# Reordering side work of a hybrid mixing layer: squares, row factors, layer norm, Fourier tiles and the output product

### Which function is being tuned?

```python
h = rms_norm(x, pre_g)
p = einsum('bsd,de->bse', h, w_in)             # 1024 -> 2560
u_a, v_a, g_a, z_b, g_b = split(p)             # 512 columns each
a = spatial_gating(gelu(u_a), gelu(v_a), w_s, b_s, ln_g, ln_b) * silu(g_a)
    # gelu(u) * (W_s layer_norm(gelu(v)) + b_s), W_s 128x128 per head, chunks of 128 tokens
b = fourier_mix(z_b, w_f, b_f) * silu(g_b)
    # Re FFT over sequence and 128 group channels, then a 128x128 product per group
y = einsum('bse,ed->bsd', concatenate([a, b]), w_out)
out = x + rms_norm(y, post_g)
```

### What does the change do?

- `steps`: two of the four squares of a block are made half a block earlier, with the loads of their rows (`xl`) ahead in the same way.
- The GpSimd part of the row factors becomes a step of its own, `rp`, placed behind the third v group; the spreading product `rb` stays a step apart. In the fourth block of a sequence `rb` and the scaling `h` move from position 8 to position 5 of the block's list, and the load of the next transposed x from 15 to 9.
- The layer norm takes the statistics of two row tiles, and then normalises both.
- The five Fourier tiles have one projection group between each two of them, and three behind the last.
- The output product makes the left 512 columns of a chunk with all 8 weight rows, then the right 512; squares follow each half. The sum of squares is added up in another order.
- For the last sequence chunk 14 is stored by SyncE before chunk 15 is finished, and the last half chunk is stored by ScalarE's queue instead of GpSimd's.

```diff
--- before.py
+++ after.py
@@ -112,10 +112,13 @@
     after = {i + 1: [("WZ", i)] for i in range(8)}
     for i, t in ((2, ("x", 8)), (3, ("x", 9)), (5, ("x", 10)), (6, ("x", 11)), (8, ("rb", 2))):
         after[i] = after[i] + [t]
+    after[7] = after[7] + [("rp", 2)]
     for i in range(4):
         after.setdefault(8 + i, []).append(("h", 8 + i))
     yield from run(mixed, after)
     yield from z(0) + z(1)
+    yield from some("x", 12, 13)
+    yield from some("xl", 14, 15)
     yield ("const", 0)
     yield from four("gate", 0) + four("gate", 1)
     for b in range(NB):
@@ -128,9 +131,12 @@
             m = n + 1
             at = {4: [("fold", n)]}
             if m < N:
-                at[0] = [("x", 4 * m), ("x", 4 * m + 1), ("xl", 4 * m + 2), ("xl", 4 * m + 3)]
-                at[5] = [("x", 4 * m + 2), ("x", 4 * m + 3)]
-            loads = [("xt", m + 1), ("xl", 4 * m + 4), ("xl", 4 * m + 5)] if m + 1 < N else []
+                at[0] = [("x", 4 * m + 2), ("x", 4 * m + 3)]
+                at[2] = [("rp", m)]
+            if m + 1 < N:
+                at[0] += some("xl", 4 * m + 4, 4 * m + 5)
+                at[8] = some("x", 4 * m + 4, 4 * m + 5) + some("xl", 4 * m + 6, 4 * m + 7)
+            loads = [("xt", m + 1)] if m + 1 < N else []
             if blk < 3:
                 tasks = v + u + gb + z(n) + ga
                 at[10] = [("rb", m)]
@@ -148,17 +154,18 @@
                 yield ("fold", n)
                 del at[4]
                 tasks = v + u[0:3] + z(n) + [("zN", b)] + u[3:4]
-                tasks += t[0] + gb[0:1] + t[1] + gb[1:3] + t[2] + gb[3:4] + t[3] + ga[0:1] + t[4] + ga[1:3] + [("B", 16 * b + g) for g in range(4)] + ga[3:4] + gate
+                tasks += t[0] + gb[0:1] + t[1] + gb[1:2] + t[2] + gb[2:3] + t[3] + gb[3:4] + t[4] + ga[0:3] + [("B", 16 * b + g) for g in range(4)] + ga[3:4] + gate
                 if m < N:
-                    at[3] = at.pop(5)
-                    at[8] = [("rb", m)] + four("h", m)
-                    at[15] = loads
+                    at[5] = [("rb", m)] + four("h", m)
+                    at[9] = loads
                 at[18] = [("xr", 16 * b + p) for p in range(5)]
             yield from run(tasks, at)
         yield ("xr", 16 * b + 5)
         for p in range(16):
+            if p == 15 and b == NB - 1:
+                yield ("wb", 16 * b + 14)
             yield ("wf", 16 * b + p)
-            if p >= 1:
+            if p >= 1 and (p < 15 or b < NB - 1):
                 yield ("wb", 16 * b + p - 1)
                 if p + 5 < 16:
                     yield ("xr", 16 * b + p + 5)
@@ -329,7 +336,7 @@
         ld_wo = [sem(f"ld_wo{i}") for i in range(2)]
         ld_nyq = sem("ld_nyq")
         st_out = [sem(f"st_out{i}") for i in range(N_XR)]
-        st_last = sem("st_last")
+        st_last = [sem(f"st_last{i}") for i in range(3)]
 
         c_set, wsb_done, cst_done, wb_done, wi_done, wia_done, wz_done, wo_done, tz_done = (
             sem("c_set"), sem("wsb_done"), sem("cst_done"), sem("wb_done"), sem("wi_done"), sem("wia_done"), sem("wz_done"), sem("wo_done"), sem("tz_done"))
@@ -490,8 +497,10 @@
                         d._wait_ge(mm["gate"], 16 * b + 12 + 4 * (s - 4))
                     d.then_inc(ld_xr[s], 16)
             o = 16 * NB - 1
+            i = out_chunk(14)
+            h.dma_start(out=out_h[NB - 1, i * 128:(i + 1) * 128, :], in_=xr[14 % N_XR])._wait_ge(fin_done, o).then_inc(st_last[2], 16)
             i = out_chunk(15)
-            h.dma_start(out=out_h[NB - 1, i * 128:(i + 1) * 128, 0:512], in_=xr[15 % N_XR][:, 0:512])._wait_ge(fin_done, o + 1).then_inc(st_last, 16)
+            h.dma_start(out=out_h[NB - 1, i * 128:(i + 1) * 128, 0:512], in_=xr[15 % N_XR][:, 0:512])._wait_ge(fin_done, o + 1).then_inc(st_last[0], 16)
 
         @block.tensor
         def _(h):
@@ -668,13 +677,13 @@
                     bank_free(kind, o, 1)
                     c = out_chunk(i)
                     ts = slice(c * 128, (c + 1) * 128)
-                    for e in range(8):
-                        lhsT = gu[:, e, ts] if e < 4 else sgb[:, e - 4, ts]
-                        for dh in range(2):
+                    for dh in range(2):
+                        for e in range(8):
+                            lhsT = gu[:, e, ts] if e < 4 else sgb[:, e - 4, ts]
                             m = h.matmul(pM[bank[kind, o, dh]][:], lhsT=lhsT, rhs=wo[:, e, dh * 512:(dh + 1) * 512], start=e == 0, stop=e == 7)
                             if e == 0 and dh == 0 and i % 4 == 0:
                                 m._wait_ge(bo_done, 16 * b + i + 4)
-                    m.then_inc(mm["wf"], 1)
+                        m.then_inc(mm["wf"], 1)
                 elif kind == "const":
                     h.wait_ge(ld_wsT, 16)
                     for var in range(2):
@@ -730,7 +739,7 @@
                         h.wait_ge(mm["R"], 2)
                         h.wait_ge(wb_done, 4)
                     if b >= 1 and blk == 0 and e == 0:
-                        h.wait_ge(mm["wf"], 16 * b)
+                        h.wait_ge(mm["wf"], 32 * b)
                     h.activation(out=gu[:, e, blk * 512:(blk + 1) * 512], in_=pM[bank[kind, o, 0]][:], func=AF.Gelu
                                  )._wait_ge(mm["u"], o + 1).then_inc(gu_done, 1)
                 elif kind == "v":
@@ -776,20 +785,30 @@
                         if j >= 2:
                             h.wait_ge(sqy_done, j - 1)
                         if o >= 8 and dh == 0:
-                            h.wait_ge(sy_done, o - 7)
+                            h.wait_ge(ty_done, o - 7)
                         if o % 16 == 0 and dh == 0:
                             h.wait_ge(vn_done, 16 * (o // 16) + 16)
                         h.activation(out=gv[j % 2][:], in_=pM[bank[kind, o, dh]][:], func=AF.Square, scale=1.0 / 32.0, accum_out=col(SSY, 2, o, dh)
-                                     )._wait_ge(mm["wf"], o + 1).then_inc(sqy_done, 1)
+                                     )._wait_ge(mm["wf"], 2 * o + dh + 1).then_inc(sqy_done, 1)
+
+            o = 16 * NB - 1
+            s, i = 15 % N_XR, out_chunk(15)
+            h.dma_start(out=out_h[NB - 1, i * 128:(i + 1) * 128, 512:D], in_=xr[s][:, 512:D])._wait_ge(fin_done, o + 2).then_inc(st_last[1], 16)
 
         @block.vector
         def _(h):
             def layer_norm(o):
 
-                n, j = divmod(o, 4)
                 bns = stt[:, BNS + o % 8 * 6:BNS + o % 8 * 6 + 6]
                 h.bn_stats(out=bns, in_=gv[o % 2][:])._wait_ge(gv_done, o + 1).then_inc(bns_done, 1)
                 h.bn_aggr(out=stt[:, MV + o % 8 * 2:MV + o % 8 * 2 + 2], in_=bns)._wait_ge(bns_done, o + 1).then_inc(mv_done, 1)
+                if o % 2 == 1:
+                    normalise(o - 1)
+                    normalise(o)
+
+            def normalise(o):
+
+                n, j = divmod(o, 4)
                 if j == 0 and n >= 2:
                     h.wait_ge(mm["gate"], 4 * (n - 2) + 4)
                     if n >= 4 and n % 4 < 2:
@@ -966,7 +985,7 @@
                 if kind == "r":
                     h.tensor_tensor(out=stt[:, RX + 4 * o:RX + 4 * o + 4], in0=stt[:, TX + 4 * o:TX + 4 * o + 4], in1=c_mh.broadcast_to([128, 4]), op=ALU.pow
                                     )._wait_ge(sqs_done, o + 1).then_inc(r_done, 1)
-                elif kind == "rb" and o >= 2:
+                elif kind == "rp":
                     ss, tx, rx = (slice(c + 4 * (o % 2), c + 4 * (o % 2) + 4) for c in (SSX, TX, RX))
                     h.tensor_tensor(out=stt[:, tx], in0=stt[:, ss], in1=c_eps.broadcast_to([128, 4]), op=ALU.add
                                     )._wait_ge(sq_done, 4 * o + 4).then_inc(xe_done, 1)
@@ -990,22 +1009,22 @@
                 elif kind == "tz":
                     h.memset(T[:, :, :, 0:1], 0.0)._wait_ge(wo_done, 8).then_inc(tz_done, 1)
                 elif kind == "wf":
-                    h.tensor_tensor(out=col(SY, 1, o), in0=col(SSY, 2, o, 0), in1=col(SSY, 2, o, 1), op=ALU.add
-                                    )._wait_ge(sqy_done, 2 * o + 2).then_inc(sy_done, 1)
-                    h.tensor_tensor(out=col(TY, 1, o), in0=col(SY, 1, o), in1=c_eps, op=ALU.add)._wait_ge(sy_done, o + 1).then_inc(ty_done, 1)
+                    h.tensor_tensor(out=col(SY, 1, o), in0=col(SSY, 2, o, 0), in1=c_eps, op=ALU.add
+                                    )._wait_ge(sqy_done, 2 * o + 1).then_inc(sy_done, 1)
+                    h.wait_ge(sy_done, o + 1)
+                    h.tensor_tensor(out=col(TY, 1, o), in0=col(SY, 1, o), in1=col(SSY, 2, o, 1), op=ALU.add)._wait_ge(sqy_done, 2 * o + 2).then_inc(ty_done, 1)
                     if o >= 8:
                         h.wait_ge(fin_done, o - 7)
                     h.tensor_tensor(out=col(RY, 1, o), in0=col(TY, 1, o), in1=c_mh, op=ALU.pow)._wait_ge(ty_done, o + 1).then_inc(ry_done, 1)
                 elif kind == "wb":
                     b, p = divmod(o, 16)
                     s, i = p % N_XR, out_chunk(p)
```

(9 more changed lines are left out.)

### What did one profiled run look like?

One profiled execution on the slowest core, in us unless ns is written; L12 is line 12 of the kernel. 1 busy time (PEld: TensorE's weight loads), 2 busy tenths in 40 slices (PEclk: granted clock), 3 DMA queues, 4 the chain that ended last, 5 costly groups with the idle time before them and its releaser, 6 DMA issues.

```text
span 882.5 us, 13277 instructions; the slowest of 8 cores (877.5 to 882.5 us)
## 1 busy us (share of the span) xinstructions
PE 830.1 (94%) x4336; PEld 419.0 (47%) x4336; DVE 574.8 (65%) x857; ACT 378.6 (43%) x761; POOL 258.7 (29%) x515
## 2 busy tenths in 40 slices
PE   4989898789999999989999999989999999999993
PEld 1445554354444554554444554554444554554441
DVE  1566464569886636659887556568886554558884
ACT  3344237442336446452336456443335545432331
POOL 0014203113443333212444224222344323312343
PEclk9899899899999999999999999999999999999997
DMA  8857447427784641608695533608496434004584
GB/s 262 268 191 254 164 134 201 136 58 229 239 296 134 191 139 53 191 9 279 195 270 204 172 100 111 187 6 286 155 290 224 144 94 145 1 1 143 171 266 184
DMA packets 44130, 149.51 MB, mean 169 GB/s; under 512 B 5440, under 2 KB 5728, under 8 KB 43936
## 3 DMA queue, kind: packets, MB, share of 16 engines
q1 hardware_dynamic: 34912, 115.37, 43.7%
q0 software_dynamic: 9152, 33.30, 9.5%
HBM read 115.06 MB, written 33.55 MB: 168 GB/s over the span
## 4 chain that ended last, share of the span: by engine, by line
PE 78%; issue 6%; DVE 5%; DMA 4%; POOL 3%; ACT 1%; SPq 1%; DVEq 0%; ACTq 0%; POOLq 0%
PE p_M L513 31%; PE p_M L674 25%; PE p_M L512 10%; PE p_M L593 5%; DMA s_T<-w_out 2%; PE p_M L657 2%; DMA s_E<-identf 1%; PE p_M L610 1%; DVE s_T L929 1%; PE p_M L568 1%; DVE s_T L928 1%; PE p_M L636 1%; PE p_M L545 1%; POOL s_stt L973 1%; POOL s_stt L984 1%
## 5 line engine op out<-in xcount | busy, mean ns | idle before, releaser
L513 PE MATMUL p_M<-s_H,s_wi 128*128 128x512 bf16 x1536 | 353.7, 385 | 1.4 <-DVE s_H L854 1.4
L513 PEld LDWEIGHTS p_M<-s_H,s_wi 128*128 128x128 bf16 x1536 | 150.5, 99 | 184.9 <-issue 10.0
L989 POOL TENSOR_TENSOR s_gu<-s_gu,s_sga 128x512 bf16<-128x512 bf16 x64 | 75.2, 1175 | 245.0 <-ACT s_sga L749 245.0
L782 ACT ACTIVATE s_gv<-p_M 128x512 f32<-128x512 f32 x128 | 75.3, 593 | 156.1 <-PE p_M L674 156.1
L674 PE MATMUL p_M<-s_wo,s_sgb 128*128 128x512 bf16 x512 | 120.9, 379 | 0.0
L674 PE MATMUL p_M<-s_wo,s_gu 128*128 128x512 bf16 x512 | 120.9, 379 | 0.0
L512 PE MATMUL p_M<-s_wi,s_H 128*128 128x512 bf16 x512 | 115.1, 383 | 6.0 <-ACT s_sga L749 4.9
L946 DVE TENSOR_TENSOR s_zt<-p_M,s_postg 128x512 f32<-128x512 f32 x128 | 82.4, 686 | 38.8 <-ACT s_gv L782 37.2
L854 DVE TENSOR_TENSOR s_H<-s_xt,p_M 128x1024 bf16<-128x1024 f32 x64 | 73.9, 1219 | 48.8 <-PE p_M L568 43.4
L884 DVE SCALAR_TENSOR_TENSOR p_M<-p_M,s_cols,s_cst 128x512 f32<-128x512 f32 x64 | 48.1, 751 | 70.8 <-PE p_M L610 70.7
L512 PEld LDWEIGHTS p_M<-s_wi,s_H 128*128 128x128 bf16 x512 | 49.8, 98 | 65.5 <-issue 8.8
(11 more groups left out here) (99 smaller groups left out, 874.3 us busy)
## 6 DMA issues: line engine op xcount, KB each, us to landing
s_xt<-xT SPq DMA_DIRECT2D x64, 512.0 KB, 7.0
s_xs<-x SPq DMA_DIRECT2D x56, 512.0 KB, 7.9
s_he<-x SPq DMA_DIRECT2D x24, 512.0 KB, 6.2
s_ho<-x SPq DMA_DIRECT2D x24, 512.0 KB, 5.8
out<-s_he POOLq DMA_DIRECT2D x24, 512.0 KB, 3.6
out<-s_ho POOLq DMA_DIRECT2D x23, 512.0 KB, 5.2
s_vn<-x SPq DMA_DIRECT2D x16, 512.0 KB, 6.1
out<-s_vn POOLq DMA_DIRECT2D x16, 512.0 KB, 5.2
```

Of the source, the lines that this page charges most:

```text
L513: return h.matmul(pm[:].rearrange("p (a c) -> p a c", a=2), lhsT=wi[:, k, c0 + 128 * j:c0 + 128 * (j + 1)], rhs=halves(Hn[:, k, :]), start ...
L782: h.activation(out=gv[j % 2][:], in_=pM[bank[kind, o, dh]][:], func=AF.Square, scale=1.0 / 32.0, accum_out=col(SSY, 2, o, dh))._wait_ge(mm ...
L989: h.tensor_tensor(out=gus, in0=gus, in1=sga[o % 2][:], op=ALU.mult)._wait_ge(sga_done, o + 1).then_inc(gm_done, 1)
```

### How fast was the old version?

| | |
|---|---|
| median of 3 runs | 885.45 us (883.07 to 897.77) |
| profiled execution | 884.04 us, span of its slowest core 882.5 us |
| spans of the 8 cores | 877.5 to 882.5 us |
| TensorE busy | 830.1 us, 94% |
| VectorE busy | 574.8 us, 65% |
| ScalarE busy | 378.6 us, 43% |
| GpSimd busy | 258.7 us, 29% |
| granted TensorE clock | 0.979 over the span; 0.92 from 100 to 150 us, 0.93 from 150 to 200 us, 1.00 from 200 to 350 us |
| last matmul of the output product | ends at 868.9 us |

### What was predicted before the run?

TensorE, busy 94% of the span, was taken as the bound, leaving only its idle time and the tail to win. Terms -4.5 + 5.4 - 2.9 - 2 - 2.5 = -6.5 us on 885.45 gave 878.5 us, range 867 to 885.

### Did it help?

The edit cost 1.1% of the run time.

The changed kernel took 893.84 us against 884.06 us before, each the median of 20 runs; the ratio is 1.0106, 95% interval 1.0094 to 1.0118: about 9 us slower. The forecast was 878.5 us. (Some executions of each kernel ran with a lower TensorE clock on a die, 0.80 to 0.82 in the two of the changed kernel; the ratio leaves them out.)

What follows compares the result with a forecast made beforehand.

Steps and rivals of the forecast that it cites:

- The longer waits: Last block of three sequences: product asked for earlier, so TensorE waits 4.3 us instead of 2.5 for the spread factors.
- What a wait costs: Three longer waits for the factors, priced by length: +5.4 us; granted clock may rise or fall, left at nothing.
- The first sequence: Spread-factor waits of blocks 2 and 3 removed, about -4.5 us; wait behind the w_out loads shortened, -2 of 4.9.
- The cut into the w_out loads: w_out loads no longer queue behind one x tile pair, but the next pair cuts in: -2 of 4.9 us.
- its case for a slower kernel: Ends at 890 us if longer waits reach 6 us each and cut w_out loads stop ScalarE 5 us more.
- The tiles: Fourier tiles spaced by one group start the last tile a group earlier, before each batch's first B product: -2.9 us.
- The end: Chunk 14's 1.29 us addition leaves the path; last halves issued sooner and apart from the GpSimd queue: -2.5 us.

### Why was the prediction wrong?

The forecast was 878.5 us, about 6.5 us faster than 885.45 us, the median of three runs; measured were 893.84 us against 884.06, ratio 1.0106. Two steps failed: the price of a TensorE pause, where the clock was left out, and the first sequence, where steps moved forward held up others in ScalarE's and SyncE's queues. The second is the larger part of the miss.

**The main cause.** In the last block of each of the first three sequences the product that spreads the row factors was moved from position 8 to position 5 of the block's list, while its factors still stood behind three layer norm factors in GpSimd's queue. TensorE stood still for 4.2 us instead of 2.5 (3.4 us in the first sequence), and came out of the pause at half clock, 2.5 us more (1.7 us in the first sequence). With the product and the scaling behind it put back at position 8 the kernel took 872.69 us, 21 us less and 1.3% under the kernel before. (That run takes away the waits as a whole; against the kernel before, which had waits of 2.2 to 2.5 us at these three places, the move cost about 10 us.) With the product left at 5 and the factors put two tiles earlier in GpSimd's order, behind one layer norm factor instead of three, it took 876.75 us. So it is the distance between the two steps in the two queues that costs, not either step.

**The longer waits: right, with the size of the pause.** The forecast was that in the last blocks TensorE would wait 4.3 us instead of 2.5 for the factors, which the layer norm by pairs would bring 1.3 us forward. The trace has 4.23 us. The 1.3 us is borne out as well: with the layer norm one by one the same wait was 5.52 us and the kernel took 897.09 us.

**What a wait costs: wrong, the first missed step.** The forecast priced each at its length, +5.4 us for the three, and left the clock "at nothing". In the trace the granted clock is 0.58 of full from 386 to 392 us, behind the 4.23 us wait, close to the lower of the two levels, 1.2 of 2.4 GHz. A projection group there took 3.62 us instead of 1.91. In the kernel before, 15 of the 16 waits of 2.5 us that the eight cores had in the second and third sequences left the matmuls at full speed; the one on the slowest core did not and cost 1.5 us more. So the term was not 4.3 - 2.5 = 1.8 us a wait but 6.7 - 2.5 = 4.2 us in the third sequence; by the longer stretches of the slowest cores, with the 0.9 us added back that the tiles gained in each, it was about 3.3, 2.8 and 4.2 us in the three sequences, 10.3 in all. The price could be seen before the run: the row for the product in the second sequence, quoted for its wait, has 1.01 us for 8 matmuls that take 0.61 us at full clock. The Trainium skill, page "TensorE: Matmul & The Clock Gate", section "Part 1: The HAM clock gate", says that the array's clock is 1.2 GHz when it has been idle and 2.4 GHz when it has been busy; this trace agrees, with the near doubling of 1.91 to 3.62 us.

**The first sequence: wrong, the second missed step and the larger.** The forecast was -4.5 us for two waits and -2 of the 4.9 us that the v projection waited behind the w_out loads. On the slowest cores TensorE reached the u groups of the last block of this sequence at 173.99 us, against 168.02 before: +6.0 us where -6.5 was forecast. The two waits did go (2.9 and 2.6 us, counted in the forecast as 2.9 and 2.3), with slow matmuls behind both on the slowest core before. But the v projection's wait grew to 6.6 us, and two others came. Two squares were put ahead of the conversion of the gate's constants on ScalarE. ScalarE stood 2.2 us until the first of their rows landed, did both squares, and the first gate waited 4.7 us for constants that had nothing to do with those rows. And two more squares and row loads were put between the w_out loads: on SyncE the row loads wait for squares and the w_out loads queue behind them. SyncE issued nothing from 135.8 to 145.67 us, ScalarE then idled 6.8 us for a w_out load, and the second new gate wait was 5.0 us. The diff shows both. The forecast looked at what the moved squares release and not at what stands behind them in the same queue. The conversion it didn't name. The cut into the w_out loads it named: in its sum it took off only part of the gain for it, and only its case for a slower kernel had ScalarE stopped 5 us more.

With the constants first the kernel took 888.29 us (-5.5), and with the squares and row loads of block 2, the third of the first sequence, behind the w_out loads 889.53 us (-4.3, at the edge of the noise, with a wait of 10.4 us for the factors in exchange). That the first gate waits for the conversion is shown by the first of these runs; how much of the time the cut loads cost is shown only roughly. The Trainium skill, page "Perfetto Trace Analysis", section "Tensor Engine Instruction (MATMUL, LD_WEIGHTS)", says that ScalarE, VectorE and GpSimd work strictly first in, first out; this trace agrees: the conversion, of 1.04 us, started only at 114.23 us, behind the squares.

**The tiles: right.** With one projection group between each two Fourier tiles, the forecast was -2.9 us for the waits ahead of the B products. None is left in the trace, and the one stretch with tiles and without a spreading product became 0.9 us shorter, for a wait of 0.7 us: 3.6 us over four sequences.

**The end: right.** With chunk 14 stored earlier and the last half chunk on ScalarE's queue, the forecast was -2.5 us; from the first output matmul of the last sequence to the end of the span took 68.8 us instead of 71.6, 2.8 less. The output product by halves cost TensorE nothing there: it was busy 57.98 us against 58.00.

**The sum.** On the slowest cores the 9.9 us between the spans are +10.3 for the spreading products (forecast +5.4), +6.0 for the rest of the first sequence (forecast -6.5), -3.6 for the tiles (-2.9) and -2.8 for the end (-2.5). Of the 16.4 us between forecast and outcome, 12.5 lie in the first sequence and 4.9 in the price of the pauses; the gains were 1.0 us better than forecast.

The gains of the change are real: with the product and the scaling back at position 8, the constants first, and the squares and row loads of block 2 behind the w_out loads, the same kernel took 865.43 us, ratio 0.9798 (0.9782 to 0.9813), 28.4 us under the changed kernel's median. About 21 of these come from the product and the scaling; the two placements in the first sequence add 7 on top of that, where they gave 10 singly.

### What carries over to other kernels?

When a step is moved forward in one engine's order, look up when its input leaves the other engine's queue, counting what stands ahead of it there: a step that is early for its data turns distance into idle time. A load or a step that may wait belongs behind the short steps that others need. Price a pause of TensorE from a row with a pause of that length, together with the matmuls behind it, not by its length alone.

### What did the runs show of the hardware?

Pauses of TensorE, and the matmuls behind them, at the same place of the last blocks of the second and third sequences, eight cores each: behind waits of 2.5 us in the kernel before, 15 of 16 kept full speed (8 spreading matmuls in 0.61 us) and one did not (1.01 us, 1.5 us lost behind the wait). Behind waits of 4.2 us in the changed kernel, all 16 were followed by matmuls at about half clock, 2.5 us lost behind each wait on the slowest core. A wait of 2.90 us in the first sequence of the kernel before was followed by 8 spreading matmuls in 1.01 us and 24 projection matmuls in 7.93 us on the slowest core, and by 0.61 and 5.41 us on the seven others. So a pause of 2.5 to 2.9 us could cost its length or up to twice that. After a wait of 0.95 us the next group took its usual 1.91 us.
